# Full 128x128 turns in place of the XT products of the triangular inverse, with copies moved between ScalarE and VectorE

### Which function is being tuned?

```python
def rwkv7_scan(S0, r, decay, k, v, a_vec, b_vec):
    def step(S, inp):
        r_t, w_t, k_t, v_t, a_t, b_t = inp
        sa = jnp.einsum('bhvk,bhk->bhv', S, a_t)
        S = S * w_t[:, :, None, :] + sa[..., None] * b_t[:, :, None, :] + v_t[..., None] * k_t[:, :, None, :]
        return S, jnp.einsum('bhvk,bhk->bhv', S, r_t)
    ...
# around it
    decay = jnp.exp(-jnp.exp(w))
    kk = kk / jnp.maximum(jnp.sqrt(jnp.sum(kk * kk, axis=-1, keepdims=True)), 1e-12)
    k = k * (1.0 + (a - 1.0) * key_a.astype(f32))
    y, S = rwkv7_scan(S0.astype(f32), r_h, d_h, k_h, v_h, -kk, kk * a_h)
    y = ((y - mu) * lax.rsqrt(var + GN_EPS)).reshape(B, T, W) * lnx_w.astype(f32) + lnx_b.astype(f32)
    y = y + bonus.reshape(B, T, W)
    return y * jax.nn.silu(gate.astype(f32)), S
```

### What does the change do?

The array XX, which held XT and X side by side, becomes two arrays X and XT with both heads of a pair side by side. Of the two groups of products in `x_made`, the one for XT goes; XT comes from four full 128x128 turns of X into bank 2 (`xt_turned`), copied out by ScalarE (`xt_out`). At the last level the one group left makes XT. Tokens, keys and outputs (`turned_av`, `turned_bk`, `out_turned`) are turned 128x128 too, where they were turned in halves. Bank 2 is no longer free for preparation, so the preparation's products all go through bank 3, one after another. G and Q leave PSUM on VectorE, with the identity added to G there, so `z_made` has no identity product. The log decay moves from VectorE to ScalarE. The steps in all lists are put in another order: `w_made` of a unit and `centred` move into the slot after, `rates_k` and `rates_b` to the head of VectorE's next slot.

```diff
+            def xt_out(u, v):
+                tT.wait(act, u, v + 1)
+                tA.inc(act.activation(flat(XT[:, u % 2]), bank[2], ACT.Copy))
...
             def x_out(u, v):
                 xT.wait(act, u, v + 1)
-                if v < NL - 1:
-                    xA.inc(act.activation(XX[:, u % 2].rearrange("p s x c k -> p (s x c k)"), both(0), ACT.Copy))
-                else:
-                    xA.inc(act.activation(XX[:, u % 2, :, 0], pair(0, 0), ACT.Copy))
+                xA.inc(act.activation(turn((X if v < NL - 1 else XT)[:, u % 2]), pair(0, 256), ACT.Copy))
...
-            def gq_out(t):
-                gT.wait(act, t)
-                gA.inc(act.activation(GQ.rearrange("p j c k -> p (j c k)"), both(4), ACT.Copy))
...
             def av_out(n):
                 avT.wait(act, n)
-                act.activation(duo(AMV[:, n % 2, :, 0:CH]), pair(6, 0), ACT.Copy)
-                avA.inc(act.activation(duo(VT[:, n % 3]), pair(6, 256), ACT.Copy))
+                act.activation(AMV[:, n % 2, 0:4, 0:CH], heads(6)[:, 0], ACT.Copy)
+                for j in range(2):
+                    act.activation(AMV[hs(1 - j), n % 2, 4:8, 0:CH], heads(6)[hs(j), 1], ACT.Copy)
+                avA.inc(act.activation(duo(VT[:, n % 3]), heads(7), ACT.Copy))
...
+        def log_decay(act, m):
+            tanh_w.wait(act, m)
+            ld_a.inc(act.activation(prep_of(m).tw[:, :, :], prep_of(m).tw[:, :, :], ACT.Identity, bias=ldc[:, 0:1], scale=-0.5 * DECAY))
...
-            def x_first(n):
+            def xt_first(n):
                 ntD.wait(dve, n)
                 for h in range(2):
                     for j in range(2):
-                        i_ = dve.tensor_tensor(XX[hs(h), n % 2, h ^ j, 0], BS[hs(j), n % 3, 4 * h:4 * h + 4, 2, :], mX1[hs(j), :].unsqueeze(1).to_broadcast([CH, 4, CH]), ALU.mult)
+                        i_ = dve.tensor_tensor(XT[hs(h), n % 2, :, j, :], BS[hs(j), n % 3, 4 * h:4 * h + 4, 2, :], mX1[hs(j), :].unsqueeze(1).to_broadcast([CH, 4, CH]), ALU.mult)
                 x0D.inc(i_)
...
-            def q_plus_r(t):
-                gA.wait(dve, t)
+            def gq_out(t):
+                gT.wait(dve, t)
+                gq = psum[:, 4:6, :].rearrange("p j (c k) -> p j c k", c=4)
                 w = slice(t % 2 * P, t % 2 * P + P)
-                qrV.inc(dve.tensor_tensor(GQ[:, :, :, CH:P].rearrange("p j c t -> p c j t"), GQ[:, :, :, CH:P].rearrange("p j c t -> p c j t"), q4(RA[t // 2 % 3][:, :, 0, w]), ALU.add))
+                for j in range(2):
+                    dve.tensor_tensor(GQ[:, j, :, 0:CH], gq[:, j, :, 0:CH], eye2[:, :].unsqueeze(1).to_broadcast([P, 4, CH]), ALU.add)
+                gV.inc(dve.tensor_tensor(GQ[:, :, :, CH:P].rearrange("p j c t -> p c j t"), gq[:, :, :, CH:P].rearrange("p j c t -> p c j t"), q4(RA[t // 2 % 3][:, :, 0, w]), ALU.add))
...
             def x_made(u, v):
                 yV.wait(pe, u, v + 1)
-                if v < NL - 1:
-                    for c, h, j in units:
-                        a = turn(v, h, j)
-                        pe.matmul(b8(a)[hs(j), 4 + c, :], XX[hs(a), u % 2, turn(v - 1, h, j), 0, c, :], Yp[hs(a), 4 * j + c, :], start=True, stop=True)
+                if v:
+                    tA.wait(pe, u, v)
                 for c, h, j in units:
-                    a = turn(v, h, j)
-                    mm = pe.matmul(b8(a)[hs(turn(v + 1, h, j)), c, :], Yp[hs(a), 4 * j + c, :], XX[hs(a), u % 2, turn(v - 1, h, j), 0, c, :], start=True, stop=True)
+                    if v < NL - 1:
+                        mm = pe.matmul(b8(h)[hs(j), 4 + c, :], XT[hs(h), u % 2, c, j, :], Yp[hs(h), 4 * j + c, :], start=True, stop=True)
+                    else:
+                        mm = pe.matmul(b8(h)[hs(across(h, j)), 4 + c, :], Yp[hs(h), 4 * j + c, :], XT[hs(h), u % 2, c, j, :], start=True, stop=True)
                 xT.inc(mm)
+
+            def turned(src, n, made):
+                for c in range(4):
+                    mm = pe.transpose(b4(2)[:, c, :], src[:, n % 2, c, :, :].rearrange("p h k -> p (h k)"), ident[:, :])
+                made.inc(mm)
+
+            def xt_turned(u, v):
+                xA.wait(pe, u, v + 1)
+                turned(X, u, tT)
...
+            def both_turned(n, first, second, made):
+                for g, src in ((6, first), (7, second)):
+                    for c in range(4):
+                        mm = pe.transpose(b4(g)[:, c, :], src[:, c, n % 2 * P:n % 2 * P + P], ident[:, :])
+                made.inc(mm)
+
             def turned_av(n):
                 smK.wait(pe, n)
-                for c in range(4):
-                    pe.transpose(b8(6)[:, c, :], RA[n // 2 % 3][hs(0), c, 1, n % 2 * P:n % 2 * P + P], ident[hs(0), hs(0)])
-                    for j in range(2):
-                        pe.matmul(b8(7)[hs(1 - j), c, :], RA[n // 2 % 3][hs(1), c, 1, toks(n, j)], ident[hs(1), hs(1)], start=True, stop=True)
-                for c in range(4):
-                    for h in range(2):
-                        mm = pe.transpose(b8(6 + h)[:, 4 + c, :], Vf[n // 2 % 2][hs(h), c, n % 2 * P:n % 2 * P + P], ident[hs(h), hs(h)])
-                avT.inc(mm)
+                both_turned(n, RA[n // 2 % 3][:, :, 1, :], Vf[n // 2 % 2], avT)
...
-                for k in range(2):
-                    for c in range(4):
-                        for h in range(2):
-                            mm = pe.matmul(b8(4 + j)[hs(h), c, :], GQ[hs(h), j, c, 0:CH] if k else ident[hs(h), hs(h)], Z[hs(h), i % 3, c, :], start=False, stop=(k == 1), skip_group_check=True)
+                for c in range(4):
+                    for h in range(2):
+                        mm = pe.matmul(b8(4 + j)[hs(h), c, :], GQ[hs(h), j, c, 0:CH], Z[hs(h), i % 3, c, :], start=False, stop=True, skip_group_check=True)
...
             def out_turned(q):
                 yn_v.wait(pe, q)
-                if unit(q + 1):
-                    zV.wait(pe, q + 1)
-                else:
-                    ys_a.wait(pe, q - 1)
-                for c, h, j in units:
-                    a = across(h, j)
-                    mm = pe.matmul(b8(4 + j)[hs(h), c, :], yc[hs(a), 4 * h + c, :], ident[hs(a), hs(a)], start=True, stop=True)
+                for c in range(4):
+                    mm = pe.transpose(b4(4)[:, c, :], yc[:, c, :], ident[:, :])
                 yt_t.inc(mm)
```

More of the change, by code:

```diff
@@ L299, in build @@
         both = lambda g: psum[:, g:g + 2, :].rearrange("p h k -> p (h k)")
+        heads = lambda g: bank[g].rearrange("p (c h k) -> p h c k", c=4, h=2)
+        turn = lambda v: v.rearrange("p c h k -> p h c k")
+        flat = lambda v: v.rearrange("p c h k -> p (c h k)")
         duo = lambda v: v.rearrange("p (h c) k -> p h c k", h=2)
@@ L349, in rwkv_sync @@
                     load_gate(s - 1)
[L350 to L353, removed]
+                if s % 2 and later(s + 5):
+                    load_lora(sp, l, (s + 5) // 2)
+                if main(s + 5) and s + 5 > LED:
+                    load_raw(sp, l, s + 5)
                 if s == NU - 1:
@@ L423, in lead_scalar @@
                 rate_w(act, m)
+                log_decay(act, m)
                 rate_a(act, m)
@@ L478, in rwkv_scalar @@
                 if unit(s):
-                    x_out(s, 0)
+                    x_first_out(s)
+                if s % 2 == 0 and later(s + 4):
+                    lora_copy(act, (s + 4) // 2)
+                if unit(s):
+                    mv_out(s)
+                if main(s + 3):
+                    mixes(act, s + 3)
                 if unit(s - 1):
                     wu_out(s - 1)
+                if unit(s):
+                    x_out(s, 0)
+                if main(s + 3):
+                    rate_w(act, s + 3)
+                if unit(s):
+                    xt_out(s, 0)
+                if unit(s - 2):
+                    post_squares(s - 2)
+                if main(s + 3):
+                    log_decay(act, s + 3)
+                if unit(s):
+                    x_out(s, 1)
                 if main(s + 3):
@@ L494, in rwkv_scalar @@
                 if unit(s):
+                    xt_out(s, 1)
+                if main(s + 3):
+                    decays(act, s + 3)
+                if unit(s):
                     x_out(s, 2)
-                if unit(s - 2):
-                    gate_tanh(s - 2)
                 if unit(s + 1):
                     av_out(s + 1)
+                if unit(s):
+                    xt_out(s, 2)
                 if main(s + 3):
@@ L516, in rwkv_scalar @@
                 if unit(s + 1):
-                    x_first_out(s + 1)
-                if main(s + 4):
-                    mixes(act, s + 4)
+                    bk_out(s + 1)
+                if unit(s):
+                    xt_out(s, 3)
+                if unit(s - 2):
+                    scaled(s - 2)
+                if unit(s):
+                    x_out(s, 4)
         def mixed(dve, m, j):
@@ L554, in rates_r @@
             xr_v.wait(eng, m)
```

(121 more changed lines are left out.)

137 lines of the change are left out of this document (52 added, 85 removed).

### Where does the old version spend its time?

How to read it: one execution, slowest core, us unless ns; L and a number is a source line. 1 busy time by engine, 2 the same in 40 slices (tenths; PEclk the granted TensorE clock), 3 DMA queues, 4 the chain that set the end, 5 groups by cost and what they waited for, 6 DMA issues and landing times. The chain is left out here.

```text
span 4402.0 us, 117089 instructions
## 1 busy us (share of the span) xinstructions
PE 3913.9 (89%) x50930; PEld 3402.4 (77%) x50930; DVE 2028.5 (46%) x4435; ACT 1542.5 (35%) x3123; POOL 739.2 (17%) x474
## 2 busy tenths in 40 slices
PE   7999999888868888879989999998888588888798
PEld 7999999777755565558989999997777455655588
DVE  6111112677735555655241111136777355565465
ACT  3000001566635665552110000015665365665421
POOL 5222221022120000002032222210212200000111
PEclk9999999999988999989989999999999799999899
DMA  3111112111114454344321111121111243543532
GB/s 142 65 71 73 73 73 79 46 54 44 43 53 136 130 172 128 106 141 147 113 83 73 73 69 72 63 83 54 44 54 35 82 154 92 174 144 109 175 124 86
DMA packets 227859, 410.70 MB, mean 93 GB/s; under 512 B 32786, under 2 KB 136980, under 8 KB 214292
## 3 DMA queue, kind: packets, MB, share of 16 engines
q1 hardware_dynamic: 213236, 320.15, 23.0%
q10 hardware_dynamic: 14112, 83.07, 4.7%
HBM read 296.39 MB, written 106.76 MB: 92 GB/s over the span
## 5 line engine op out<-in xcount | busy, mean ns | idle before, releaser
L2332 PE MATMUL psum<-x_hi,w_parts 128*128 128x416 f32 x2640 | 933.2, 354 | 43.6 <-POOL w_parts L2212 18.4
L2335 PE MATMUL psum<-x_hi,w_parts 128*128 128x416 f32 x2640 | 934.9, 354 | 0.0
L2334 PE MATMUL psum<-x_lo,w_parts 128*128 128x416 f32 x2624 | 918.5, 350 | 0.0
L2228 DVE TENSOR_TENSOR arena<-psum,arena 128x416 f32<-128x416 f32 x330 | 195.1, 593 | 1194.7 <-PE psum L2335 1190.4
L2332 PEld LDWEIGHTS psum<-x_hi,w_parts 128*128 128x128 f32 x2640 | 498.2, 189 | 54.0 <-POOL w_parts L2212 20.7
L2334 PEld LDWEIGHTS psum<-x_lo,w_parts 128*128 128x128 f32 x2624 | 494.9, 189 | 8.9 <-issue 0.6
L2335 PEld LDWEIGHTS psum<-x_hi,w_parts 128*128 128x128 f32 x2640 | 497.4, 188 | 3.4
L1405 DVE TENSOR_SCALAR_CACHE_REDUCE arena<-psum 128x512 f32<-128x512 f32 (+3 forms) x640 | 357.5, 607 | 298.9 <-PE psum L1497 161.8
L371 ACT ACTIVATE arena<-arena 128x256 f32<-128x256 f32 x16 | 8.2, 515 | 1329.2 <-POOL arena L2216 1329.2
L1525 PE MATMUL psum<-arena 128*128 128x128 f32 x2176 | 309.8, 284 | 63.9 <-ACT arena L1318 46.7
L1497 PE MATMUL psum<-arena 64*128 64x512 f32 (+3 forms) x1280 | 323.3, 609 | 46.0 <-SPq L108 23.6
(11 more groups left out here) (348 smaller groups left out, 6431.2 us busy)
## 6 DMA issues: line engine op xcount, KB each, us to landing
arena<-in_cache_k SPq DMA_DIRECT2D x256, 256.0 KB, 2.8
arena<-in_cache_v SPq DMA_DIRECT2D x256, 256.0 KB, 3.0
out_proj_t<-arena ACTq DMA_DIRECT2D x60, 1040.5 KB, 4.1
arena<-in_w_in SPq DMA_DIRECT2D x66, 512.0 KB, 3.5
arena<-out_proj_t SPq DMA_DIRECT2D x96, 257.0 KB, 3.5
arena<-out_proj_t SPq DMA_DIRECT2D x24, 1024.0 KB, 6.0
x_res<-in_x SPq DMA_DIRECT2D x10, 1664.0 KB, 12.6
m_raw<-mixed_t SPq DMA_DIRECT2D x8, 1664.0 KB, 10.5
```

The lines of the kernel that those rows point to most:

```text
L2228: dve.tensor_tensor(ost[:, b % 2, 1 + g * TG:1 + (g + 1) * TG], bank[PB[q % 7]][:, 0:TG], RSTD[:, cols(g)], ALU.mult).then_inc(p_ev, 1)
L2332: pe.matmul(bank[PB[q % n]][:, 0:TG], w_hi[:, b % 3, k, :], x_hi[:, g, k, :], start=(k == 0), stop=False)
L2334: pe.matmul(bank[PB[q % n]][:, 0:TG], w_hi[:, b % 3, k, :], xl, start=False, stop=False)
L2335: mm = pe.matmul(bank[PB[q % n]][:, 0:TG], w_lo[:, b % 3, k, :], x_hi[:, g, k, :], start=False, stop=(k == KT - 1))
```

### How long did it take before?

| what | value |
|---|---|
| measured | 4379.33 us |
| profiled execution: its time / its span | 4403.81 / 4402.0 us |
| PE busy over the span | 3913.9 us (89%) |
| DVE, ACT, POOL busy over the span | 2028.5 (46%), 1542.5 (35%), 739.2 us (17%) |
| granted TensorE clock, mean | 0.951 |
| last `x_out` of a unit (L437), in all | x32, from 836.6 to 3462.5 us |
| the same between 3000 and 3400 us | x13, mean 600 ns |
| PE instructions between 3000 and 3400 us | x3213, x3257, x3200, x3302 in four windows of 100 us |

### What did the forecast say?

TensorE was taken to bound the RWKV stages; 1.2 us less work and 0.5 us less idle time per slot gave 1.7 us x 32 = 54 us, less a tenth to a third: likeliest 4330 us, range 4275 to 4390.

### Did it help?

New time over old: 0.9762, so faster.

The changed kernel takes 4274.44 us (median of 4 runs, 4270.17 to 4279.19) against 4378.27 us for the kernel before on the same chip: ratio 0.9762, 95% interval 0.9746 to 0.9779. That is 103.8 us less, or 3.2 us for each of the 32 slots. The forecast was 4330 us, range 4275 to 4390: the direction held, the size was twice the one forecast, just outside the range.

The account below looks back on a forecast made before the run.

Parts of the forecast that it names:

- the direction: Whole kernel: the change makes it faster by over 0.2%, chance 0.76; within 0.2% 0.08, slower 0.16.
- idle time for "issue" follows the number of instructions: TensorE within groups: removing some 230 of 1000 instructions per slot cuts idle time by about 0.5 us.
- the exchange of XT products for turns gains nothing by itself: TensorE, four levels: sixteen products give back 0.51 us per level, four full turns cost 0.55, so almost no gain.
- the rest of the change takes 1.2 us of work from TensorE: TensorE per slot: net work falls about 1.2 us, from turns of tokens and keys and the state's identity products.
- Turns of tokens and keys: TensorE per slot: tokens' turns drop from 2.25 to 1.1 us, 1.15 less; keys give back nothing, perhaps minus 0.4.
- The state's identity products: TensorE, products of the state: two groups of half the size, worth 0.5 us per slot.
- TensorE bounds the stage: RWKV stages: TensorE is the bound, busy 85.75 of 100 us, against VectorE 77.23 and ScalarE 63.04.
- What was to take gain back: VectorE's added work, ScalarE's extra copies and preparation through one bank: expected to eat a tenth to a third of the gain.
- VectorE's own work: VectorE per slot: evacuating G and Q minus log decay adds about half a microsecond; busy some 83% at 29.5 us.
- stall on the in-order lists: Levels wait for turn, copy and mask; slot grows half to one microsecond, about 4400 us; slower at all: chance 0.16.

### Why the prediction had the direction right and the size wrong

**The main cause.** The change gained 103.8 us because TensorE's list in the RWKV stages became shorter by 456 of some 1950 instructions per slot (the work on one unit of 128 tokens; there are 32). Before, TensorE waited for its own instructions: they come in blocks of 256, no two fetches began closer together than 3.26 us, and the 256 instructions of 128 small matmuls (64x64) are used up in 1.9 us. It stood idle for 3.75 us of a slot of 29.8 us, most of it inside groups at the border of a block, and stands idle for 0.63 us of 26.2 us now. Two runs show it, of kernels whose outputs are not the reference's. With XT made by products again in the changed kernel, 224 instructions more per slot at the same price on the array (0.58 us for a group of products, 0.59 for the four turns), it took 65 us longer by the ratios (0.9911 against 0.9762), and idle time rose from 7.2 to 27.6 us in 300. Waits for copies made up a quarter of that rise. With XT's products left out of the kernel before, it took 94 us less for at most 66 us of work, and its waits for "issue", the ones that nothing in the profile explains, halved from 3.3 to 1.7 us per slot.

**The step that failed: idle time for "issue" follows the number of instructions, 0.5 us per slot.** That it falls with the instructions was right; the size was not. It was taken as a share of the idle time like the share of the instructions. The waits for "issue" fell from 37.4 us in 11.4 slots to 5.7 us in 11.5, from 3.3 to 0.5 us per slot: 2.8 us, over five times what was forecast, while instructions fell by 23%. At 7.5 blocks a slot, 3.95 us each, TensorE often needed the next block before it was there; with 5.9 blocks and wide turns between the dense groups, 4.41 us each, it hardly ever does.

**That the exchange of XT products for turns gains nothing by itself** was right for the array: a group of products took 0.52 us to the start of the next group (median), the four turns take 0.59. But the exchange also takes out 224 instructions per slot, and undoing it alone gives back 65 of the 104 us. The prediction priced a group of small products by the time to the next group, which is the price only where instructions are at hand.

**That the rest of the change takes 1.2 us of work from TensorE** did not come true, and it was most of the forecast's 1.7 us per slot. TensorE was busy for 26.0 us of a slot and is busy for 25.5 us; the half clock of before accounts for up to 1.05 us of the 26.0 (an estimate: half of 23.9 us in 11.4 slots). At one clock, then, the work is between half a microsecond less and half a microsecond more, and not 1.2 us less. So the direction held in part by luck: the largest term of the sum was not there, and the idle time, put at less than half of it, carried 3.1 of the 3.6 us. The parts:

- Turns of tokens and keys were put at 0.75 us less in sum, 1.15 for the one and 0.4 back for the other. From the start of one group to the start of the next, waits included, the two took 3.1 us per slot and take 2.0.
- The state's identity products were put at 0.5 us. The two groups of 32 in `z_made` took 0.99 us each; the two groups of 16 take about half of that, so 1.0 us went. These products use two quarters of the array and take 28 to 31 ns each, not 14.
- Not seen: preparation through one bank made the two rate products one after the other, 2.2 us per slot against 1.2.
- Not seen: the outputs of tokens now use two quarters of the array, 28 ns per instruction against 14.4, 0.9 us more per slot.

**The clock was missing from the sum.** In two stretches of 660 us in all, the kernel before ran at 1.2 GHz for 51 us; the changed kernel, in 600 us, always at 2.4 GHz. At half speed 51 us cost at most some 25 us of work, 1.1 us per slot of the traced run. The clock fell twelve times, and of the 5 us before a fall TensorE had stood idle for 1.5 us on average (0.9 to 2.4), where the stage's share would be 0.6. The Trainium skill, page "TensorE: Matmul & The Clock Gate", section "A second HAM failure mode: psum-queue depth-cycling", tells of a clock that swings when TensorE idles often and briefly between groups of matmuls; this trace agrees, with 0.96 granted where it idles for 13% of the time and 1.00 where it idles for 2%. But with idle time at 9% and XT by products the clock stayed at 0.99 to 1.00, and with all products put back it was 0.96 in the first stage at idle time of 10%, so idle time alone doesn't decide it.

**That TensorE bounds the stage** held. Twice the turns in the changed kernel, 54 us of TensorE work, cost 46 us.

**What was to take gain back** was put at a tenth to a third, and did not come as forecast. VectorE's own work grew from 22.9 to 23.5 us per slot, as much as was said; it is busy 90% of the stage, not 83%, because the slot became shorter, and it did not become the bound. The levels did not stall on the in-order lists: TensorE waited 1.4 us in 300 for copies by ScalarE. With all products back and the order, the moved copies and the one bank of the change kept, the kernel took 1.0022 of the time before: together these gain nothing.

### What carries over to other kernels?

Where TensorE runs many small matmuls, look for waits for "issue" inside groups and divide the stage's time by its blocks of 256 instructions. If that comes near 4 us, as here, suspect that instructions are short. In this kernel a wide instruction in place of several small ones then gained even at equal array time, and of 46 us of added work half was free. Price a group of small products by its instructions as well as by its nanoseconds, and check that they alternate over all four quarters of the array.

### What did the runs show of the hardware that was not expected?

- Instruction supply: q8 brought 256 instructions per packet of 16 KB, each packet taking about 1.1 us. Over these kernels the long gaps at borders ended 2.16 us or more after the last fetch began, and the next fetch began 0.97 us or more after such a gap. It looks as if no second block were held ready, which was not tested by itself.
- A full 128x128 turn in fp32 is one matmul instruction, and the next one starts 0.11 us later; a 64x64 product in fp32 is two, at 14 to 15 ns each if all four quarters take turns, and 28 to 31 ns if only two do: 0.48 against 1.08 us for a group of 32. The Trainium skill, page "TensorEngine Tiling (Array Packing)", section "Tiling Modes", has four independent tiles in 64x64 mode, and the trace agrees.
- The kernel before ran from 4361 to 4399 us in sixteen runs on one chip, from 4377 to 4381 us in the four beside the changed kernel, and its profiled execution was 25 us slower than those four. Whether the waits for instructions make it vary, and what profiling adds, was not tested.
